# The hand-over from gate/up to down in a conditioned decoder layer: weight sums half a tile forward, four operand groups loaded ahead of the activation stores, and another order on ScalarE

**Trace summary.** One profiled execution on the slowest core, in us unless ns is written; L12 is line 12 of the kernel. 1 busy time (PEld: TensorE's weight loads), 2 busy tenths in 40 slices (PEclk: granted clock), 3 DMA queues, 4 the chain that ended last, 5 costly groups with the idle time before them and its releaser, 6 DMA issues.

```text
span 1284.6 us, 16022 instructions
## 1 busy us (share of the span) xinstructions
PE 1213.5 (94%) x5878; PEld 1009.4 (79%) x5878; DVE 770.6 (60%) x979; ACT 607.4 (47%) x852; POOL 622.1 (48%) x429
## 2 busy tenths in 40 slices
PE   5899999999997899999799999999999978999996
PEld 5678888888886798787678888888888857888885
DVE  3655345254487464546986666666666654856787
ACT  6343626345453665616654444444444324434433
POOL 2039769668952455214766566566566655000000
PEclk8999999999998999999999999999999999999998
DMA  9614342524722403010525544345535346968633
GB/s 314 198 35 121 97 111 66 131 65 116 194 54 41 165 19 136 1 33 1 199 80 164 150 129 147 116 115 164 164 118 162 119 169 219 352 216 291 214 131 131
DMA packets 177422, 174.91 MB, mean 136 GB/s; under 512 B 15999, under 2 KB 142284, under 8 KB 175692
## 3 DMA queue, kind: packets, MB, share of 16 engines
q1 hardware_dynamic: 176992, 173.90, 44.0%
q10 hardware_dynamic: 364, 0.14, 0.0%
HBM read 139.90 MB, written 34.12 MB: 135 GB/s over the span
## 4 chain that ended last, share of the span: by engine, by line
PE 63%; POOL 14%; issue 7%; DVE 6%; ACT 2%; DMA 2%; POOLq 0%; SPq 0%; ACTq 0%; DVEq 0%
PE ps L2844 18%; PE ps L2846 18%; PE ps L2845 18%; POOL ada_raw L1167 4%; POOL ada_raw L1170 3%; PE ps L3104 3%; POOL w_split L1150 3%; POOL ada_raw L1172 2%; DMA b_raw<-in_w_down_dram 1%; DVE sub_tmp L2246 1%; DVE inv_lanes L2250 1%; POOL ada_sum L1176 1%; PE ps L3134 1%; PE ps L3239 1%; PE ps L3240 1%
## 5 line engine op out<-in xcount | busy, mean ns | idle before, releaser
L2844 PE MATMUL ps<-h_p,w_units 128*128 128x512 f32 x616 | 240.7, 391 | 6.0 <-POOL w_units L1327 4.1
L2846 PE MATMUL ps<-h_p,w_units 128*128 128x512 f32 x616 | 240.4, 390 | 0.0
L2845 PE MATMUL ps<-h_p,w_units 128*128 128x512 f32 x616 | 240.2, 390 | 0.0
L2844 PE MATMUL ps<-h,w_split 128*128 128x512 f32 x448 | 178.0, 397 | 2.2 <-DVE h L2106 2.2
L2845 PE MATMUL ps<-h,w_split 128*128 128x512 f32 x448 | 176.0, 393 | 0.0
L2846 PE MATMUL ps<-h,w_split 128*128 128x512 f32 x448 | 175.7, 392 | 0.0
L1327 POOL TENSOR_TENSOR w_units<-f_units,w_units 128x512 fp32r<-128x512 f32 x88 | 121.5, 1392 | 104.3 <-ACT w_units L1874 47.4
L2844 PEld LDWEIGHTS ps<-h_p,w_units 128*128 128x128 f32 x616 | 115.9, 188 | 31.9 <-issue 7.0
L2845 PEld LDWEIGHTS ps<-h_p,w_units 128*128 128x128 f32 x616 | 115.9, 188 | 24.1
L2846 PEld LDWEIGHTS ps<-h_p,w_units 128*128 128x128 f32 x616 | 115.9, 188 | 24.1
L2844 PE MATMUL ps<-db_split,da_split 128*128 128x512 f32 x308 | 120.9, 392 | 13.4 <-ACT ps L1945 12.1
(11 more groups left out here) (386 smaller groups left out, 2392.8 us busy)
## 6 DMA issues: line engine op xcount, KB each, us to landing
w_up_raw<-in_w_up_dram SPq DMA_DIRECT2D x44, 512.0 KB, 6.0
ada_raw<-in_ada_w_dram SPq DMA_DIRECT2D x32, 512.0 KB, 4.0
w_raw<-in_w_in_dram SPq DMA_DIRECT2D x28, 512.0 KB, 5.5
a_raw<-act_dram SPq DMA_DIRECT2D x25, 512.0 KB, 6.1
t_raw<-in_w_down_dram SPq DMA_DIRECT2D x22, 512.0 KB, 4.9
act_dram<-cg SPq DMA_DIRECT2D x22, 512.0 KB, 3.2
t_dram<-t_out SPq DMA_DIRECT2D x11, 1024.0 KB, 5.2
b_raw<-t_dram SPq DMA_DIRECT2D x20, 512.0 KB, 5.8
```

The source lines that it names most:

```text
L2844: pe.matmul(dst, a_hi, b_hi, start=(first and n == 0), stop=False, skip_group_check=onto)
L2845: pe.matmul(dst, a_hi, b_lo, start=False, stop=False, skip_group_check=onto)
L2846: mm = pe.matmul(dst, a_lo, b_hi, start=False, stop=(last and n == len(pairs) - 1), skip_group_check=onto)
```

**Starting point.**

- time, median of 3 runs: 1288.78 us (1286.19 to 1291.08)
- the profiled execution's own time: 1286.46 us
- its span in the trace: 1284.6 us
- PE busy: 1213.5 us (94%)
- DVE busy: 770.6 us (60%)
- ACT busy: 607.4 us (47%)
- POOL busy: 622.1 us (48%)
- share of PE in the chain that ended last: 63%
- `t_raw<-in_w_down_dram`, 22 transfers: 512 KB each, 4.9 us to landing
- `act_dram<-cg`, 22 transfers: 512 KB each, 3.2 us to landing
- `t_dram<-t_out`, 11 transfers: 1024 KB each, 5.2 us to landing

**Task.**

```python
h = rmsnorm(x, norm2_w[i]) * (1.0 + sc2) + sh2
gate, up = jnp.split(causal_dwconv(h @ w_up[i], conv_ff_w[i]), 2, axis=-1)
x = x + gt2 * ((jax.nn.silu(gate) * up) @ w_down[i])
...
return rmsnorm(x, norm_f_w)
```

**Change tried.** On DVE the two halves of each weight sum move forward: half `f % 2` of sum `f // 2` is made in tile `f` (before: one tile later), the second half of the last sum is made at the start of the last tile, and tile 2 makes one half more. The loads and stores of the sums move on SP accordingly, with one load ahead of the loop. The two `t_raw` buffers swap places, because one of them overlaps the operand buffers of groups 2 and 3. On SP, groups 2 and 3 are now loaded straight after groups 0 and 1, before the last-but-one activation store and the last sum's store; the last activation store goes behind groups 4 and 5, and the wait for it before the last group of product 2 only. On ACT, `take_c11` stands ahead of `down_top(2)` and `tap_gate` ahead of `down_top(3)`.

```diff
-        t_raw = [sb(f"t_raw{n}", base + o * KIB, [2, D]) for n, o in enumerate((80, 88))]
+        t_raw = [sb(f"t_raw{n}", base + o * KIB, [2, D]) for n, o in enumerate((88, 80))]
...
             load_sums(0)
+            load_sums(1)
             for f in range(2, FT):
                 load_up(f)
                 store_act(f - 2)
-                if f % 2:
-                    load_sums(f // 2)
+                if f == 3 or f > 2 and f % 2 == 0:
                     store_sums(f // 2 - 1)
+                if f % 2 and f < FT - 1:
+                    load_sums((f + 1) // 2)
             sp.wait_ge(s.up_lo, 7 * FT)
             for g in range(2):
                 load_first_down(g)
+            sp.wait_ge(s.t_sum, 4 * (KP - 1))
+            for g in range(2, 4):
+                load_first_down(g)
             store_act(FT - 2)
             store_sums(KP - 1)
-            for g in range(2, 4):
-                load_first_down(g)
-            store_act(FT - 1)
             sp.wait_ge(s.t_saved, 16 * KP)
             for g in range(4, DG):
                 load_first_down(g)
-            sp.wait_ge(s.act_out, 16 * FT)
+            store_act(FT - 1)
             sp.wait_ge(s.prod_mm, product_done(FT - 1, 4))
             for g in range(DG):
                 load_b(group(2, g))
+                if g == DG - 1:
+                    sp.wait_ge(s.act_out, 16 * FT)
                 load_a(2, g)
...
                     down_top(0)
                     down_top(1)
+                    take_c11(f)
                     down_top(2)
-                    take_c11(f)
+                    tap_gate(f)
                     down_top(3)
-                    tap_gate(f)
                 tap_up(f)
...
                 if f:
                     keep_u2(f)
+                if not more:
+                    sum_down(f // 2, 1)
                 if more:
                     sum_w(f + 1, 5)
                     sum_w(f + 1, 6)
...
                 if more:
                     sum_w(f + 1, 7)
-                if f:
-                    sum_down((f - 1) // 2, (f - 1) % 2)
-                if not more:
-                    sum_down(f // 2, 1)
+                if f in (1, 2):
+                    sum_down(0, f - 1)
+                elif f and more:
+                    sum_down(f // 2, f % 2)
                 take_c12(f)
...
                 conv_up(f)
+                if f == 2:
+                    sum_down(1, 0)
```

**Predicted.** PE was taken to bound the kernel on both sides of the hand-over; 12.12 us of wait, 1.4 us of slow restart and perhaps 0.66 us make 14.2 us, less half a microsecond, giving 1275 us, range 1272 to 1281.

**After the run.** New time over old: 0.987, so faster.

| | before | after |
|---|---|---|
| time, median | 1287.62 us (1286.19 to 1291.08, 4 runs) | 1270.88 us (1270.05 to 1273.11, 4 runs) |
| ratio after to before | | 0.987, 95% interval 0.9855 to 0.9884 |
| the profiled execution's own time | 1286.46 us | 1271.7 us |
| its span | 1284.6 us | 1269.9 us |
| first gate/up product starts | 619.42 us | 620.37 us |

The change makes the kernel 1.3 per cent faster (1.16 to 1.45 by the interval). The last line of the table holds the gain: down takes 15.74 us less from its first to its last matmul. Gate/up takes the same (429.45 us before, 429.55 us after), and so does what follows the last matmul (10.77 and 10.76 us). The profiled run of the kernel after reached gate/up 0.95 us later, in code that the change does not touch, so its span is 14.7 us shorter and not 15.7.

The account below looks back on a forecast made before the run.

Parts of the forecast that it names:

- the whole wait: PE's 12.12 us idle after the first quarter of down's first group, until ACT copies the last gate block; all should go.
- each link: Late sums on DVE, group loads behind SP's store, gate copy behind group 2 on ACT: the change takes out each.
- The sum of 14.2 us: Gain expected at the start of down: 12.12 us wait, 1.4 us slow restart, perhaps a 0.66 us wait.
- the hand-over: Passage from gate/up to down, claimed as the one place where PE, which bounds both sides, stands still.
- the slow restart: Six PE matmuls after the long wait take 2.73 us (1062.51 to 1065.24); 1.4 us should go.
- the 0.66 us wait: PE's wait for the copy at line 2668; perhaps it goes too, 0.66 us.
- The half microsecond taken off: Deducted for a late activation store (first group's last quarter waits 1 to 2 us) and tile 2's extra half sum (up to 1 us).
- The strongest case against: Sum stores ahead of odd tiles' gate/up loads: some ten loads 2 us late, 20 us lost, 1295 us; chance of slower 0.02.
- The range: Forecast time of the whole kernel: 1272 to 1281 us around 1275 us; chance of faster 0.94.

**Why the prediction was right in its mechanism and too small in its size.**

**The main cause.** Before the change PE stood still for 12.12 us after the first quarter of down's first group, because the operands of down's third group were loaded only after the last weight sum had been made and its store issued at 1051.48 us, and ACT, which works in order, held the gate copy back behind that load. The change loads that group at 1035.64 us. From its first to its last matmul down takes 209.22 us instead of 224.96, and PE no longer waits in it. The sums moved forward alone bring 10.57 of these 15.74 us, the loads put ahead of the stores alone 13.22, both together 15.75; the two gains overlap, since either edit by itself removes the 12.12 us wait.

**That the whole wait would go: right.** The prediction read the chain from DVE's last sum over SP's store and load and ACT's high part to PE, and said that the change takes out each link. In the trace after, PE is busy 30.00 of 30.00 us from 1040 to 1070 us, where it had been busy 17.22.

**That each link mattered, the order on ACT too: not so.** The prediction counted the new place of the gate copy among the links without asking what it would be worth. With the order on ACT alone the kernel took 1287.64 us, ratio 1.0003 (0.9988 to 1.0017): the copy came at 1043.03 us, but the gate tap still stood behind the late group, and PE waited 11.89 us two quarters later. With the old order put back into the changed kernel, down took 209.21 us from its first to its last matmul, the same as with the new one. The engine that the profile names as releaser was the last to hand the wait on, and not where it came from.

**The sum of 14.2 us: too small by 1.5 us.** This is the step that failed: a size, and one term put at nothing, not the mechanism. The prediction called the hand-over the one place where PE stands still, and added up idle times as the trace prints them (12.12 and 0.66 us) and 1.4 us for the slow restart; a third wait, of 0.67 us for POOL some 19 us later, was left out without a reason. Counted from start to start, with 0.23 us between the starts of two matmuls at full clock, the same events cost more. Here is the kernel before: PE's timeline at the two ends of the long wait, at the 0.66 us wait and at the wait that the prediction left out, with the two SP lines that lead to that one:

```profile
1050.01 0.39 PE L2846 MATMUL ps<-db_split,da_split 128*128 128x512 f32 x1
...
1065.62 0.39 PE L2845 MATMUL ps<-db_split,da_split 128*128 128x512 f32 x1
...
1066.55 0.39 PE L2846 MATMUL ps<-db_split,da_split 128*128 128x512 f32 x1
...
1067.94 0.40 PE L2845 MATMUL ps<-db_split,da_split 128*128 128x512 f32 x1
...
1072.70 0.33 SPq L978 DMA_DIRECT2D act_dram<-cg  x1
1073.08 0.43 SPq L1001 DMA_DIRECT2D r<-act_dram  x1
...
1085.19 0.39 PE L2846 MATMUL ps<-db_split,da_split 128*128 128x512 f32 x1
1086.24 0.50 PE L2844 MATMUL ps<-db_split,da_split 128*128 128x512 f32 x1 [0.67 <-POOL db_split L1353]
1086.58 0.40 PE L2845 MATMUL ps<-db_split,da_split 128*128 128x512 f32 x1
```

A matmul is printed with 0.39 us but the next one starts 0.23 us after it, so 0.16 us of every gap hide in the bar before it, and the first matmul after a gap of this kind keeps the next one 0.34 us away, 0.11 more than usual. The printed 0.67 us at 1086.24 us is thus a loss of 1.05 - 0.23 + 0.11 = 0.93 us, and the 0.66 us wait, from the matmul at 1066.55 us to the one at 1067.60 us, the same. The long wait costs 1062.51 - 1050.01 - 0.23 = 12.27 us, and the restart up to 1065.62 us 3.11 - 7 x 0.23 = 1.5 us. Together these are 15.6 us, and 15.74 were measured. Against the prediction's terms that is 12.27 for 12.12, 1.5 for 1.4, 0.93 for 0.66, and 0.93 for nothing. The wait for POOL was in the trace and not in the sum: the load behind it, issued at 1073.08 us, stood on SP behind the last activation store of 1072.70 us, which the change moves.

The Trainium skill says in "Perfetto Trace Analysis", in its opening note, that matmul busy time is a bad metric for how close a kernel is to roofline, because matmuls are pipelined; as to the pipelining these rows agree, with each matmul printed to end 0.16 us after the next one has started.

**The half microsecond taken off: not needed.** The prediction feared 1 to 2 us because the last-but-one activation store queues behind twice the load bytes. The store did land late: the gate tap, which waits for it, started at 1049.57 us, 10.95 us after the store was issued, where such a store took 3.2 us in the median before. But the copy at the end of that path was done 1.4 us before PE asked for it. Gate/up, for whose third tile the prediction feared 1 us, took 429.55 us instead of 429.45.

**The strongest case against: did not occur.** Stores of weight sums now stand ahead of the odd tiles' gate/up loads, and 20 us were put at risk should each of these loads come too late. In the trace after, PE is busy 19.00 of 19.00 us in each of three windows from 981 to 1038 us, of the length of a tile, and the 429.55 us of gate/up as a whole leave no room for such a loss.

**The range: its low end lay too near.** The forecast was 1275 us with a range of 1272 to 1281. With the sum right and nothing taken off, 1288.78 less 15.7 gives 1273.0 us, inside the range, and the median came out at 1270.88. No trace puts the other 2.2 us down to the change. The time of before was 1287.62 us with a fourth run added, but 1288.75 in 13 later runs, and the time of each of the five kernels with the change or parts of it, plus what its down stretch gained, gives 1286.5 to 1288.3 us: the times scatter by about as much, and the interval allows a gain of 14.9 to 18.7 us. The six traces reach the first gate/up product anywhere from 618.26 to 623.39 us, in code that is the same in all of them. A range that begins 2.6 us under the prediction's own full sum (1288.78 less 14.2 is 1274.6 us) had no room for a spread of 5 us that the times of before already showed (1286.19 to 1291.08).

**Left open.** With the sums alone, 5.17 us of the gain were missing; how much of that is the queue's and how much ACT's order was not separated, nor whether the order on ACT would count where group 2 lands a few microseconds later.

**What to carry to other kernels.**

Follow a long wait back past the engine that released it, through every queue that works in order, to the first thing that was late in its own right; reordering the last link alone only moves the wait. Where two links stand one behind the other, moving either may win most of the gain, so test them alone before crediting both. Count a PE gap from matmul start to matmul start, add every small gap behind the large one, and set the range from the spread of the runs as well as from the sum.

**What the runs showed of the hardware.**

PE's clock. In the kernel before, the first matmuls after the 12.12 us wait ran at a granted clock of 0.50, the lower of its two levels (1.2 GHz):

```profile
1062.50:1065.30 2.80, 2.79 (x7) 2.23 (x8) 0.00 (x0) 2.68 (x3) 2.80 (x2) 0.50 0.03 6
```

With ACT's order alone the wait of 11.89 us was followed by the same slow matmuls, printed with 0.63 us each. With the sums alone, waits of 1.59 and 2.02 us in the same place left the granted clock at 1.00 from 1040 to 1070 us. So cutting a long wait into short ones also saved the restart here.

The sums on DVE. Before the change three of the last sum's four operations took 2.76 to 2.88 us each, beside POOL operations of 2.8 us; in the kernel after, the one of 1037.20 us took 1.94 us, beside a POOL operation that ended at 1038.59 us, and the one of 1039.17 us took 0.69 us, with POOL idle. The Trainium skill says in "SBUF — State Buffer", section "Who interferes with whom", that a DVE instruction with two SBUF inputs contends with a GpSimd instruction that reads SBUF; these rows agree, with a factor of four between 2.76 and 0.69 us. No run tried the sums late and POOL idle, so it is not shown how much of the late end that was.

The queue. In the kernel with the loads alone, groups of 1024 KB issued back to back were taken up by ACT at 1037.87, 1040.56 and 1043.27 us, 2.7 us apart, while PE used up a group in about 5.4 us (24 matmuls that start 0.227 us apart).
